# Two score buffers and a new order of steps in the attention stage of a two-layer hybrid decoder kernel

## The chip, the cores and the metric

The kernel runs on one core of one Trainium2 chip, in a single launch. The metric is device time in microseconds (us), as the median over runs. Engines are named as in the profile: PE (TensorE), DVE (VectorE), ACT (ScalarE), POOL (GpSimd), SP (SyncE, here the issuer of most DMAs).

## What is computed

Two layers, each over 512 prompt tokens, 16 learned meta tokens and 8 sample tokens (536 columns). A layer normalizes its input, makes one wide projection, and feeds two branches that are merged, projected and followed by a SwiGLU FFN. The change touches only the stage where two pieces run side by side.

The first is the prompt's sparse attention (8 query heads, 4 key heads, width 64). The choice of keys has by then been made and stands as an additive mask:

```python
s = jnp.einsum('btngd,btknd->btngk', qg, k_sel.astype(jnp.float32)) * (HEAD_DIM ** -0.5)
s = jnp.where(valid[:, :, None, None, :], s, -jnp.inf)
p = jax.nn.softmax(s, axis=-1)
o = jnp.einsum('btngk,btknd->btngd', p, v_sel.astype(jnp.float32))
```

The second is a gated linear recurrence (4 heads, key and value width 128):

```python
scores = jnp.einsum('bthk,bshk,btshk->bths', q, k, decay)
o = jnp.einsum('bths,bshv->bthv', scores, v) + jnp.einsum('bthk,bhkv->bthv', q * jnp.exp(b), S0)
S = jnp.exp(b_last)[..., None] * S0 + jnp.einsum('bshk,bshv->bhkv', k * jnp.exp(b_last[:, None] - b), v)
```

The decay between two positions of a chunk is handled by seven levels of halving (halves of 64, 32, ... 1): at each level the scores between an early and a late half are a plain product of exponentially scaled keys and queries.

## The kernel before, in words

Every engine has a queue of its own, written out by hand in program order; a wait at the head of a queue holds everything behind it. Semaphores carry the hand-overs.

The attention is cut into 17 blocks (`BLK`): a block is a row tile `j` of up to 128 queries and, for `j` below 4, one head pair `n2`; block 3 holds the last 16 rows of all heads. A block has 128, 256, 384, 512 or (block 3) 528 keys (`WIDTH`), and two streams `s`, one for each head of the pair. The steps of one block `b` are:

- `qk(b)` on PE: scores into the PSUM tile `acc[s]`.
- `att_scores(b)` on DVE (line 2484): mask added, scaled, the row's extreme into `row_st`, result into the SBUF tile `E[:, s]`.
- `att_exps(b)` on ACT (line 1721): exponential in place, the row sum into `row_st`.
- the reciprocal on DVE (line 2493), which waits for both exponentials.
- the scaling in `att_probs(b)` on ACT (line 1729), in place.
- `turn(b)` on PE (line 1143; in the rows it is the helper `transpose`, line 785): transposes of `E` into the PSUM tile `work[0]`. It waits for the scaling, for the copies out of `work[0]` of the block before, and for `pv_drained` of the block before, because `pv` writes the same bank.
- two copies into `pT` on ACT (line 1735), in the second half of `att_probs(b)`.
- `pv(b)` on PE (line 1159): product with the values. It waits for the copies.
- `att_drain(b)` on ACT (line 1635): the result out of `work[0]`.

`E` holds one block, so `att_scores(b)` waits for `turn(b - 1)`.

Beside the blocks, tables (`PE_AHEAD`, `PE_AMID`, `PE_BEHIND` and the same for ACT and DVE) set steps of the recurrence to block numbers. A level `lev` runs so: `diff` on DVE (lines 2392 and 2394), `exp` on ACT (line 1650), `product` on DVE (lines 2401 and 2403), then two groups of eight products on PE (line 1211): `("level", lev, 0)` and `("level", lev, 1)`. Both use the whole PSUM tile `work[1]`, so the second waits until DVE has taken the first out of it with `scores` (line 2373). Levels 0 to 6 stand at blocks 4, 6, 7, 9, 10, 12 and 13; their first products ahead, their second ones amid. Later steps are `key_exp` and `query_exp` on ACT (lines 1665 and 1672), `decayed_keys` and `decayed_queries` on DVE (lines 2410 and 2418), and from block 14 on the chunks' `decayed`, `rec_out`, `state` and the samples' `rank1`.

The order of one pass `block` of the loop, before:

- PE: steps ahead; `qk(block + 1)`; `turn(block)`; steps amid; `pv(block)`; steps behind.
- ACT: `att_exps(block)`; `att_drain(block - 1)`; steps ahead; scaling and copies of `block`; steps behind.
- DVE: `att_scores(block)`; steps ahead; reciprocal of `block`; steps behind.

The weight buffers `raw[2]` and `raw[3]` are `[128, 8, 128]`. From the end of the gate units (`UC`) until the output projection the units that use them load only the first four of the eight rows.

Of the kernel before, what the change touches and what calls it, by code (L numbers as in the profile page):

```python
# [76 lines left out]
def build(nc, t, out):  # L77
# [10 lines left out]
    P = 128  # L88
# [11 lines left out]
    ATT_SCALE = 64 ** -0.5  # L100
# [97 lines left out]
    with ctx:  # L198
# [54 lines left out]
        row_st = sb("row_st", [P, 2, 4])  # L253
# [181 lines left out]
        def short_turned(s):  # L435

            return pT[:, s, :, :].rearrange("p c t -> p (c t)")

# [341 lines left out]
        def _(pe):  # L780
# [17 lines left out]
            for L in range(DEPTH):  # L798
# [332 lines left out]
                def turn(block, s):  # L1131

                    n2, j = BLK[block]
                    ps = turn_tile_of(s)
                    if L * BLOCKS + block:
                        pe.wait_ge(turn_drained[s], L * BLOCKS + block)
                        wait(pe, "pv_drained", L, BLOCKS, block)
                    wait(pe, "probs", L, 2 * BLOCKS, 2 * block + s + 1)
                    hold(pe)
                    for c in range(j + 1):  # L1140
                        w = min(P, WIDTH[j] - c * P)
                        at = ps[0:w, c * P:c * P + P] if c < 4 else last_turn(s)
                        mm = transpose(at, E[:, s, c * P:c * P + w])
                    mm.then_inc(turn_filled[s], 1)
# [157 lines left out]
                qk(0)  # L1302
                for block in range(STEPS):
                    rec_steps(PE_AHEAD.get(block, ()))
                    if block < BLOCKS - 1:
                        qk(block + 1)
# [98 lines left out]
        def _(act):  # L1405
# [32 lines left out]
            for L in range(DEPTH):  # L1438
# [175 lines left out]
                so(act.activation(row_st[:, 0, 1:2], eps[:, 0:1], ACT.Exp))  # L1614
# [101 lines left out]
                def att_exps(block):  # L1716

                    w = WIDTH[BLK[block][1]]
                    for s in range(2):
                        act.wait_ge(qk_drained[s], L * BLOCKS + block + 2)  # L1720
                        act.activation(E[:, s, 0:w], E[:, s, 0:w], ACT.Exp, bias=row_st[:, s, 0:1],
                                       scale=-1.0, accum_out=row_st[:, s, 2:3]).then_inc(S["exps"], 1)

                def att_probs(block):

                    j, w = BLK[block][1], WIDTH[BLK[block][1]]
                    for s in range(2):
                        wait(act, "recips", L, BLOCKS, block + 1)
                        act.activation(E[:, s, 0:w], E[:, s, 0:w], ACT.Copy, scale=row_st[:, s, 3:4])\
                            .then_inc(S["probs"], 1)  # L1730
# [107 lines left out]
        def _(vec):  # L1838
# [28 lines left out]
            for L in range(DEPTH):  # L1867
# [603 lines left out]
                def att_scores(block):  # L2471
# [6 lines left out]
                    for s in range(2):  # L2478
                        vec.wait_ge(qk_filled[s], L * BLOCKS + block + 1)
                        ps = acc[s][:, :, :].rearrange("p a b -> p (a b)")  # L2480
                        if block:
                            vec.wait_ge(turn_filled[s], L * BLOCKS + block)
                        hold(vec)
                        vec.tensor_tensor_reduce(E[:, s, 0:w], ps[:, 0:w], mask, -ATT_SCALE, 3e38,
                                                 ALU.add, ALU.min, row_st[:, s, 0:1]).then_inc(qk_drained[s], 1)
# [152 lines left out]
```

## Time and profile before

| what | us |
|---|---|
| median of 3 runs | 2117.18 |
| range of the runs | 2116.33 to 2117.87 |
| the profiled execution | 2115.17 |
| its span, first to last instruction | 2113.4 |
| PE busy in the span | 1988.2 (94%) |
| DVE, ACT, POOL busy | 1201.4, 787.7, 761.9 |

The mean granted clock of TensorE is 0.978 of full speed. The stage that the change touches runs once in each layer, from about 411 to 551 us and from about 1446 to 1586 us of the span. A busy share of PE is an average: the long projections before and after the stage keep it near full, the stage itself does not. A row's start is in us from the start of the span.

### The profile page before, as it was taken

The numbers are of one execution on the slowest core, as the hardware profiler recorded it, in microseconds if no ns is written. First come the engines' busy times: TensorE is split into PE (matmuls) and PEld (weight loads), VectorE is DVE, ScalarE is ACT, GpSimd is POOL, SyncE is SP. The second block draws the span as 40 slices with busy tenths as digits, with TensorE's granted clock in tenths as the row PEclk, the third lists the DMA queues.
The fourth block names the chain that finished last, engine by engine and source line by source line (L and its number), as shares of the span: only waits on it lengthen the run. The fifth ranks groups of instructions, "written<-read, shape, count | busy, mean of one in ns | idle before, by whom it ended". The sixth has DMA issues, their size and how long they took to land.

```text
span 2113.4 us, 40129 instructions
## 1 busy us (share of the span) xinstructions
PE 1988.2 (94%) x15610; PEld 1888.3 (89%) x15610; DVE 1201.4 (57%) x2159; ACT 787.7 (37%) x1219; POOL 761.9 (36%) x414
## 2 busy tenths in 40 slices
PE   6999999888999999999999899998889999999998
PEld 5988899866789999999998889997668999999998
DVE  4477788676566442154337787985754654413433
ACT  4244222476324333222423342235742333322233
POOL 2633347200134344443455223650002444344333
PEclk9999999999999999999999999998998999999999
DMA  5232235202322322322341323541033322223322
GB/s 156 93 90 61 71 117 170 86 1 80 114 85 84 96 86 75 98 88 75 95 140 62 82 59 83 154 126 54 1 107 107 105 86 86 79 88 99 89 71 79
DMA packets 309375, 189.18 MB, mean 90 GB/s; under 512 B 15905, under 2 KB 295553, under 8 KB 308225
## 3 DMA queue, kind: packets, MB, share of 16 engines
q1 hardware_dynamic: 299616, 160.51, 26.3%
q0 software_dynamic: 4224, 16.78, 2.3%
q10 hardware_dynamic: 5408, 10.16, 1.4%
q8 instruction: 85, 1.39, 0.3%
q14 instruction: 42, 0.34, 0.1%
HBM read 167.47 MB, written 18.10 MB: 88 GB/s over the span
## 4 chain that ended last, share of the span: by engine, by line
PE 66%; issue 22%; POOL 5%; DVE 4%; ACT 2%; DMA 1%; POOLq 0%; SPq 0%; DVEq 0%; ACTq 0%
PE acc L823 60%; POOL w_lo L680 4%; PE work L962 1%; POOL k_sel L746 1%; DVE std L1909 1%; PE work L785 1%; PE work L1065 1%; PE work L849 1%; PE work L1027 1%; PE work L911 1%; DMA cst<-in_constants_dram 0%; DVE idx_relu L1917 0%; ACT w_hi L1416 0%; DVE rnorm L1882 0%; PE work L984 0%
## 5 line engine op out<-in xcount | busy, mean ns | idle before, releaser
L680 POOL TENSOR_TENSOR w_lo<-raw,w_hi 128x1024 fp32r<-128x1024 f32 (+3 forms) x290 | 630.9, 2177 | 1229.6 <-ACT w_hi L1416 1229.2
L823 PE MATMUL acc<-normed,w_hi 128*128 128x268 f32 x5696 | 958.3, 290 | 6.3 <-POOL w_lo L680 2.8
L823 PEld LDWEIGHTS acc<-normed,w_hi 128*128 128x128 f32 x5696 | 801.7, 190 | 29.4 <-issue 21.0
L1416 ACT ACTIVATE w_hi<-raw 128x1024 fp32r<-128x1024 f32 (+1 forms) x290 | 293.2, 1012 | 938.7 <-PE acc L823 938.7
L823 PE MATMUL acc<-normed,w_lo 128*128 128x268 f32 x2848 | 585.8, 287 | 0.0
L823 PEld LDWEIGHTS acc<-normed,w_lo 128*128 128x128 f32 x2848 | 446.5, 189 | 0.0
L823 PE MATMUL acc<-hidden,w_hi 128*128 128x268 f32 x1408 | 231.5, 286 | 0.0
L823 PEld LDWEIGHTS acc<-hidden,w_hi 128*128 128x128 f32 x1408 | 197.0, 188 | 0.0
L823 PE MATMUL acc<-hidden,w_lo 128*128 128x268 f32 x704 | 144.1, 286 | 0.0
L2581 DVE TENSOR_TENSOR hidden<-act_f,hidden 128x536 f32 x44 | 93.2, 2119 | 50.7 <-ACT hidden L1809 50.7
L2574 DVE TENSOR_TENSOR silu<-silu,rnorm 128x536 f32<-128x536 f32 x44 | 83.3, 1894 | 59.2 <-ACT silu L1806 59.2
L823 PEld LDWEIGHTS acc<-hidden,w_lo 128*128 128x128 f32 x704 | 109.7, 188 | 0.0
L823 PE MATMUL acc<-merged,w_hi 128*128 128x268 f32 x512 | 84.7, 287 | 9.6 <-POOL w_lo L680 9.6
L2556 DVE TENSOR_TENSOR x<-acc,x 128x536 f32<-128x536 f32 x32 | 22.9, 717 | 112.4 <-PE acc L823 112.4
L2591 DVE TENSOR_TENSOR x<-acc,x 128x536 f32 x16 | 11.5, 716 | 125.6 <-PE acc L823 125.6
L823 PEld LDWEIGHTS acc<-merged,w_hi 128*128 128x128 f32 x512 | 71.7, 188 | 10.4 <-POOL w_lo L680 5.4
L2571 DVE TENSOR_TENSOR silu<-acc,rnorm 128x536 f32<-128x536 f32 x44 | 31.5, 717 | 84.7 <-PE acc L823 84.0
L2577 DVE TENSOR_TENSOR act_f<-acc,silu 128x536 f32<-128x536 f32 x44 | 31.5, 716 | 80.2 <-PE acc L823 80.0
L1211 PE MATMUL work<-X 128*128 128x128 f32 x448 | 61.6, 295 | 9.2 <-issue 8.9
L1211 PEld LDWEIGHTS work<-X 128*128 128x128 f32 x448 | 57.6, 208 | 13.3 <-issue 13.1
L1444 ACT ACTIVATE relu<-work 128x256 f32<-128x256 f32 (+4 forms) x66 | 31.6, 503 | 86.0 <-PE work L962 68.1
L785 PEld LDWEIGHTS work<-cst,E 128*128 128x128 f32 x176 | 19.7, 146 | 44.4 <-issue 43.7
(335 smaller groups left out, 2820.8 us busy)
## 6 DMA issues: line engine op xcount, KB each, us to landing
raw<-in_w_in_dram SPq DMA_DIRECT2D x90, 512.0 KB, 3.7
raw<-in_w_gu_dram SPq DMA_DIRECT2D x88, 512.0 KB, 3.7
raw<-in_w_down_dram SPq DMA_DIRECT2D x32, 384.0 KB, 3.3
raw<-in_w_down_dram SPq DMA_DIRECT2D x32, 320.0 KB, 3.0
gate_scratch<-gate_out ACTq DMA_DIRECT2D x32, 268.0 KB, 3.0
normed<-gate_scratch SPq DMA_DIRECT2D x4, 2144.0 KB, 10.0
raw<-in_w_o_dram SPq DMA_DIRECT2D x16, 512.0 KB, 4.0
raw<-in_w_pa_dram SPq DMA_DIRECT2D x16, 256.0 KB, 3.4
```

The costliest lines, as they stand in the source:

```text
L680: pool.tensor_tensor(w_lo[s][:, 0:kt, :], raw[slot][:, 0:kt, :], w_hi[s][:, 0:kt, :].bitcast(f32), ALU.subtract).then_inc(lo_done, 1)
L746: pool.indirect_dma_start(dst[:, i, :], None, rows, bass.IndirectOffsetOnAxis(row_idx[:, i:i + 1].bitcast(u32), 0))\
L785: return pe.transpose(dst, src, ident[0:k, 0:k])
L823: mm = pe.matmul(acc[o][:, half, 0:HT], w[s][:, k, :], mov[:, part, k0 + k, half * HT:(half + 1) * HT], start=start and n == 0, stop=stop ...
L1211: mm = pe.matmul(ps[:, m * P:(m + 1) * P], at[:, h, c * P:(c + 1) * P], at[:, h, c * P:(c + 1) * P], start=True, stop=True)
L1416: act.activation(w_hi[slot % 2][:, 0:kt, :], raw[slot][:, 0:kt, :], ACT.Copy).then_inc(hi_done, 1)
L1444: act.activation(dst, ps if src is None else src, func, **kw).then_inc(drained[slot_of(item)], 1)
L2556: TT(halves(x[:, k, :]), acc[i][:, :, 0:HT], halves(x[:, k, :]), ALU.add).then_inc(taken[i], 1)
L2571: TT(halves(silu[:, :]), acc[0][:, :, 0:HT], halves(rnorm[:, :]), ALU.mult).then_inc(taken[0], 1)
L2574: TT(silu[:, :], silu[:, :], rnorm[:, :], ALU.mult).then_inc(S["up_scaled"], 1)
L2577: TT(halves(act_f[:, :]), acc[1][:, :, 0:HT], halves(silu[:, :]), ALU.mult).then_inc(taken[1], 1)
L2581: TT(hidden[:, 1, ds(g, 1), :].rearrange("p a t -> p (a t)"), act_f[:, :], hidden[:, 0, ds(g, 1), :].rearrange("p a t -> p (a t)").bitcast ...
```

## The change

Scores and probabilities get a second buffer. `scores_of(block, s, lo, hi)` gives `E` for odd blocks, and for even blocks the upper four rows of `raw[2 + s]`, 512 columns wide; the 528 columns of block 3 are odd. `row_st` gets a second set as well. `att_scores(b)` now waits for `turn(b - 2)`.

The order of one pass is changed on three engines. PE: `turn(block)`; steps ahead; `qk(block + 2)`; steps amid; `pv(block)`; steps behind. ACT: `att_exps(block + 1)`; steps ahead; the copies of `block` (now `att_turned`); the scaling of `block + 1`; `att_drain(block)`; steps behind. DVE: `att_scores(block + 1)`; steps ahead; the reciprocal of `block + 1`; steps behind. Ahead of the loop stand `qk(0)` and `qk(1)` on PE, exponential and scaling of block 0 on ACT, and on DVE a wait for POOL's last reading of `raw[3]`, then `att_scores(0)`; block 0's reciprocal opens DVE's first pass.

```diff
+        def scores_of(block, s, lo, hi):
+
+            return E[:, s, lo:hi] if block % 2 else raw[2 + s][:, 4:8, :].rearrange("p k n -> p (k n)")[:, lo:hi]
...
-                        mm = transpose(at, E[:, s, c * P:c * P + w])
+                        mm = transpose(at, scores_of(block, s, c * P, c * P + w))
...
                 qk(0)
+                qk(1)
                 for block in range(STEPS):
-                    rec_steps(PE_AHEAD.get(block, ()))
-                    if block < BLOCKS - 1:
-                        qk(block + 1)
                     if block == 0:
                         wait_drained(pe, L, "sel_swap")
...
                     if block < BLOCKS:
                         turn(block, 0)
                         turn(block, 1)
+                    rec_steps(PE_AHEAD.get(block, ()))
+                    if block + 2 < BLOCKS:
+                        qk(block + 2)
                     rec_steps(PE_AMID.get(block, ()))
...
+                att_exps(0)
+                att_probs(0)
                 for block in range(STEPS):
-                    if block < BLOCKS:
-                        att_exps(block)
-                    if 0 < block <= BLOCKS:
-                        att_drain(block - 1)
+                    if block + 1 < BLOCKS:
+                        att_exps(block + 1)
                     rec_steps(ACT_AHEAD.get(block, ()))
                     if block < BLOCKS:
-                        att_probs(block)
+                        att_turned(block)
+                    if block + 1 < BLOCKS:
+                        att_probs(block + 1)
+                    if block < BLOCKS:
+                        att_drain(block)
                     rec_steps(ACT_BEHIND.get(block, ()))
...
-                        if block:
-                            vec.wait_ge(turn_filled[s], L * BLOCKS + block)
+                        if block >= 2:
+                            vec.wait_ge(turn_filled[s], L * BLOCKS + block - 1)
...
+                vec.wait_ge(lo_done, L * UNITS + UC + 15 + 5)
+                att_scores(0)
                 for block in range(STEPS):
-                    if block < BLOCKS:
-                        att_scores(block)
+                    if block == 0:
+                        att_recips(0)
+                    if block + 1 < BLOCKS:
+                        att_scores(block + 1)
                     rec_steps(DVE_AHEAD.get(block, ()))
-                    if block < BLOCKS:
-                        wait(vec, "exps", L, 2 * BLOCKS, 2 * block + 2)
-                        vec.reciprocal(row_st[:, :, 3], row_st[:, :, 2]).then_inc(S["recips"], 1)
+                    if block + 1 < BLOCKS:
+                        att_recips(block + 1)
                     rec_steps(DVE_BEHIND.get(block, ()))
```

## Rows read from the trace of the kernel before

**Rows 1.** Stretches: length, then each engine's busy us (instructions), PEclk, DMA share, GB/s

```profile
411.10:550.90 139.80, 112.97 (x923) 89.86 (x923) 95.94 (x215) 88.13 (x217) 1.71 (x2) 0.92 0.19 58
1446.00:1585.80 139.80, 113.57 (x920) 89.59 (x919) 95.11 (x214) 87.82 (x217) 1.18 (x1) 0.92 0.19 58
446.99:513.59 66.60, 50.64 (x415) 40.41 (x414) 51.04 (x93) 47.09 (x123) 0.00 (x0) 0.93 0.08 23
1484.33:1548.82 64.49, 49.16 (x416) 38.28 (x415) 50.49 (x92) 47.19 (x123) 0.00 (x0) 0.97 0.08 20
```

**Rows 2.** Waits, 409 to 551: who for whom, us, times, longest

```profile
PE work L785 <- ACT E L1729: 13.8, 8, 3.3
...
PE work L1159 <- ACT pT L1735: 4.0, 8, 0.7
```

**Rows 3.** Timeline of PE, layer 0: start, us, what, [idle before <-releaser]

```profile
415.25 0.60 PE L785 MATMUL work<-cst,K 128*8 128x128 f32 x4
...
446.99 1.09 PE L1159 MATMUL work<-pT,tok 128*64 128x128 f32 x16
...
470.12 1.61 PE L1159 MATMUL work<-pT,tok 128*64 128x128 f32 x16 [0.73 <-ACT pT L1735]
471.66 3.13 PE L1211 MATMUL work<-X 128*128 128x128 f32 x16
...
475.92 1.95 PE L1211 MATMUL work<-X 128*128 128x128 f32 x16
477.80 0.44 PE L1159 MATMUL work<-pT,tok 128*64 128x128 f32 x4
...
513.59 1.12 PE L1159 MATMUL work<-pT,tok 128*64 128x128 f32 x8
```

**Rows 4.** Groups by line and shape, 411 to 551: count, busy us, mean ns, idle before

```profile
L1650 ACT ACTIVATE X<-X 128x1056 f32<-128x1056 f32 x8 | 9.1, 1133 | 0.0
...
L1721 ACT ACTIVATE E<-E,row_st 128x512 f32<-128x512 f32 x8 | 5.7, 713 | 0.5 <-DVE row_st L2484 0.5
...
L2403 DVE TENSOR_TENSOR X<-X,K 128x1056 f32<-128x1056 f32 x4 | 5.0, 1251 | 0.0
...
L1665 ACT ACTIVATE X<-proj_rec 128x128 f32<-128x128 f32 x16 | 5.0, 394 | 0.0
...
L1735 ACT ACTIVATE pT<-work 128x512 f32<-128x512 f32 x8 | 4.6, 596 | 4.5 <-PE work L785 4.5
...
L1635 ACT ACTIVATE proj_att<-work 128x128 f32<-128x128 f32 x16 | 4.3, 266 | 1.9 <-PE work L1159 1.8
...
L1721 ACT ACTIVATE E<-E,row_st 128x256 f32<-128x256 f32 x8 | 4.0, 499 | 0.0
```

**Rows 5.** Timeline of DVE, layer 0, columns as in Rows 3

```profile
413.72 1.48 DVE L2336 TENSOR_SCALAR K<-proj_rec 128x536 f32<-128x536 f32 x4
...
416.43 0.17 DVE L2493 RECIPROCAL row_st<-row_st 128x2 f32<-128x2 f32 x1 [0.69 <-ACT E L1721]
...
417.88 0.40 DVE L2484 CUSTOM_DVE_ANT_0 E<-acc,sc 128x256 f32<-128x256 f32 x1
...
478.02 0.70 DVE L2373 COPY_PREDICATED Asc<-level_mask,work 128x512 f32<-128x512 uint8 x1 [0.96 <-PE work L1211]
...
503.75 1.29 DVE L2373 COPY_PREDICATED Asc<-level_mask,work 128x512 f32<-128x512 uint8 x1
```

**Rows 6.** DMA issues of the whole span: KB each, median us to landing

```profile
normed<-gate_scratch SPq DMA_DIRECT2D x4, 2144.0 KB, 10.0
...
s<-in_state_rec_dram SPq DMA_DIRECT2D x8, 512.0 KB, 4.1
```

**Rows 7.** Stretches chosen for PE's granted clock, columns as in Rows 1

```profile
419.10:422.60 3.50, 3.48 (x16) 3.29 (x16) 2.42 (x10) 1.97 (x7) 0.00 (x0) 0.53 0.38 98
...
507.00:511.70 4.70, 1.38 (x10) 0.51 (x9) 4.39 (x5) 1.19 (x5) 0.00 (x0) 0.98 0.70 191
511.70:514.60 2.90, 2.88 (x16) 2.17 (x16) 1.38 (x5) 1.84 (x5) 0.00 (x0) 0.50 1.06 341
```

More of the change, by code:

```diff
@@ L252, in build @@
         sel_o = sb("sel_o", [P, 2, NB, 4])
-        row_st = sb("row_st", [P, 2, 4])
+        row_st = sb("row_st", [P, 2, 2, 4])
         base = (nc.sbuf_base + 63) // 64 * 64
@@ L1612, in _ @@
                     behind(n + 8)
-                so(act.activation(row_st[:, 0, 1:2], eps[:, 0:1], ACT.Exp))
+                so(act.activation(row_st[:, 0, 0, 1:2], eps[:, 0:1], ACT.Exp))
                 for e in range(2):
@@ L1720, in att_exps, with att_turned @@
                         act.wait_ge(qk_drained[s], L * BLOCKS + block + 2)
-                        act.activation(E[:, s, 0:w], E[:, s, 0:w], ACT.Exp, bias=row_st[:, s, 0:1],
-                                       scale=-1.0, accum_out=row_st[:, s, 2:3]).then_inc(S["exps"], 1)
+                        at, st = scores_of(block, s, 0, w), row_st[:, block % 2, s, :]
+                        act.activation(at, at, ACT.Exp, bias=st[:, 0:1], scale=-1.0, accum_out=st[:, 2:3])\
+                            .then_inc(S["exps"], 1)
                 def att_probs(block):
+                    w = WIDTH[BLK[block][1]]
+                    for s in range(2):
+                        at = scores_of(block, s, 0, w)
+                        wait(act, "recips", L, BLOCKS, block + 1)
+                        act.activation(at, at, ACT.Copy, scale=row_st[:, block % 2, s, 3:4]).then_inc(S["probs"], 1)
+                def att_turned(block):
                     j, w = BLK[block][1], WIDTH[BLK[block][1]]
[L1727 to L1730, printed above, removed]
                     for s in range(2):
@@ L2480, in att_scores, with att_recips @@
                         ps = acc[s][:, :, :].rearrange("p a b -> p (a b)")
-                        if block:
-                            vec.wait_ge(turn_filled[s], L * BLOCKS + block)
+                        if block >= 2:
+                            vec.wait_ge(turn_filled[s], L * BLOCKS + block - 1)
                         hold(vec)
-                        vec.tensor_tensor_reduce(E[:, s, 0:w], ps[:, 0:w], mask, -ATT_SCALE, 3e38,
-                                                 ALU.add, ALU.min, row_st[:, s, 0:1]).then_inc(qk_drained[s], 1)
+                        vec.tensor_tensor_reduce(scores_of(block, s, 0, w), ps[:, 0:w], mask, -ATT_SCALE, 3e38,
+                                                 ALU.add, ALU.min, row_st[:, block % 2, s, 0:1])\
+                            .then_inc(qk_drained[s], 1)
+                def att_recips(block):
+                    st = row_st[:, block % 2, :, :]
+                    wait(vec, "exps", L, 2 * BLOCKS, 2 * block + 2)
+                    vec.reciprocal(st[:, :, 3], st[:, :, 2]).then_inc(S["recips"], 1)
+                vec.wait_ge(lo_done, L * UNITS + UC + 15 + 5)
+                att_scores(0)
                 for block in range(STEPS):
-                    if block < BLOCKS:
-                        att_scores(block)
+                    if block == 0:
+                        att_recips(0)
+                    if block + 1 < BLOCKS:
+                        att_scores(block + 1)
                     rec_steps(DVE_AHEAD.get(block, ()))
-                    if block < BLOCKS:
-                        wait(vec, "exps", L, 2 * BLOCKS, 2 * block + 2)
-                        vec.reciprocal(row_st[:, :, 3], row_st[:, :, 2]).then_inc(S["recips"], 1)
+                    if block + 1 < BLOCKS:
+                        att_recips(block + 1)
                     rec_steps(DVE_BEHIND.get(block, ()))
```

## The prediction, made before the result was known

> **What bounds the kernel now.** I read the stretches of the span first. The stage appears in both layers with the same length, 139.8 us, and there PE is busy for only 113.0 and 113.6 us of it, DVE for about 95, ACT for about 88 [rows 1]. No engine is full. The reader is to see in this that the stage is bound by the chain between the engines, not by any one of them: some 27 us a layer in which PE waits. Since PE goes straight from the stage into the merge's projections, I take a microsecond there as one of the total.
>
> The waits come next. The largest of PE is for the scaled probabilities: 13.8 us in 8 waits, the longest 3.3 us; then 4.0 us in which `pv` waits for the copies [rows 2]. These are what the second buffer addresses. The timeline of PE then gives a clock for the whole stage: `pv(4)` starts at 446.99 and `pv(14)` at 513.59, 66.6 us for ten passes; the same stretch of the second layer takes 64.5 us [rows 1, 3]. I cost the change mostly by this stretch, because in it blocks and levels share every queue.
>
> **What goes.** With scores, exponential and reciprocal of block b+1 done during pass b, `turn(b)` should find its probabilities ready. That is worth at most the 13.8 us of the waits, and 4.0 us more if the copies too are always covered by the products and scores that now stand between `turn` and `pv` [rows 2]: 17.8 us a layer. Nothing is computed more or less: the same 17 blocks, and both buffers are SBUF tiles of the same type, so instructions keep their durations. The wait for POOL's last reading of `raw[3]` costs nothing if POOL has finished the gate units' low parts before the stage, which it must have for PE's last gate unit to run.
>
> **What comes in its place: a loop.** In program order of the changed kernel, ACT drains `pv(b-1)`, then does the steps behind pass b-1 (a level exponential), then `att_exps(b+1)`. DVE's reciprocal of b+1 waits for that, and behind it in DVE's queue stand the steps behind pass b: the level's two products (or a difference) and the first `scores`. PE's second eight level products wait for these `scores`, and `pv(b)` stands behind them on PE. So `pv(b)` cannot start until a chain has run that begins with `pv(b-1)`. Before, this loop was open at two places: `att_exps(b)` stood ahead of the drain of b-1, and the steps behind a pass stood ahead of that pass's drain.
>
> The chain has a price from rows. Means: drain 0.27, level exponential 1.13, one exponential 0.50 (256 keys) to 0.71 (512), DVE product 1.25 (the decayed keys are two more of that size), copies 0.60 each at 512 keys [rows 4]; a `scores` 0.70, at late levels up to 1.29 [rows 5]; eight products of a level in 1.95 us at full clock, `pv` 0.44 to 1.09 [rows 3]. Rows of one engine overlap by about 0.1 us, and I put 0.1 us for each hand-over. Pass 9, from the start of `pv(8)` to that of `pv(9)`: `pv` 1.0, drain with hand-overs 0.45, exponential 1.0, two exponentials 1.0, reciprocal 0.1, two products 2.3, `scores` 0.65, hand-over 0.1, second products 1.95: 8.55 us, against 477.80 - 470.12 = 7.68 before [rows 3]. A pass without levels has a shorter chain on ACT alone, since the copies now stand behind `att_exps(b+1)` and the level exponential ahead. Pass 5: `pv` 1.05, drain 0.45, exponential 0.95, two exponentials 1.0, exponential 1.0, copies 0.45, hand-over 0.1: 5.0 us. Pass 13 is the worst: `pv` 1.05, drain 0.45, eight key exponentials 2.35 (0.39 each, overlapped), two exponentials 1.0, four short ones 0.8 (an estimate, half of the 1.57 of four long ones), decayed keys on DVE 2.45, `scores` 1.1 of 1.29 overlapped, hand-over 0.1, products 1.95: 11.25 us [rows 3 to 5].
>
> Passes 5 to 14 come to 5.0, 8.3, 7.5, 5.15, 8.55, 7.05, 5.45, 10.1, 11.25 and 4.65 us in this way: 73.0 us. Before it is 66.6 and 64.5, mean 65.5: +7.5 us a layer. Between passes PE also waits for the drain ahead of `turn(b)`, some 0.5 us, but that lies inside the chain. Bounds: 0.4 us less a pass gives +3.5; ACT or DVE late by 0.3 us more a pass gives +10.5.
>
> **The start.** DVE's order is now scores 0, reciprocal 0, scores 1, keys. The keys ran from 413.72 in the gap ahead of the reciprocal at 416.43 [rows 5]; now they stand behind it and behind scores 1 (two of 0.40, overlapped, 0.7 us), and end at about 418.7 instead of 415.2. PE's transposes of the samples' keys, at 415.25 [rows 3], wait for them, and `turn(0)` behind them. That is about 2.3 us late, and the later copies of `v_turn`, behind the drain of block 3 on ACT, hold the first level products to about 442.8. The waits for probabilities that go in passes 1 to 4 pay for most of it: I put `pv(4)` at 447.65, +0.7. Bounds: -2 (all of the late keys hidden) to +3 (none).
>
> **The end.** After `pv(14)` the attention has two blocks left and PE is filled by the chunks. One `qk` that stood behind `pv(14)` is already done (1.05), and the rest is as before: -1.4, bounds -2 to +1. The state loads on SP wait for the last level products and so are issued about 9 us later; they land 4.1 us after issue, and the first use is some 10 us on. The gate return takes 10.0 us and is read only behind the stage [rows 6]. Both stay hidden.
>
> **PE's clock.** In stretches behind low activity PE is granted half of its speed, 1.2 of 2.4 GHz: 0.50 behind a stretch with 1.38 us busy of 4.70, 0.53 early in the stage, 1.00 elsewhere [rows 7]. A level's eight-product group is then 3.13 instead of 1.95 us [rows 3]. My passes stand at full clock except for the first diagonal; the measured ones have such spells in them. The chain leaves PE idle for 2 us or more in passes 5, 8, 11, 12 and 13, so spells remain, partly hidden where the first products have slack. I add 1.7 us a layer, bounds -2 (fewer spells than now) and +6 (every idle pass followed by one, unhidden).
>
> **The sum.** 7.5 + 0.7 - 1.4 + 1.7 = 8.5 us a layer, 17 us for two. The profiled execution took 2115.17 us, so 2132.2; the median of the runs is 2.0 us higher, so 2134.2, and I predict 2134.
>
> **Rivals.** First, faster: the waits for probabilities go and no chain takes their place, because ACT gets its drain and exponential done beside PE's products and DVE's reciprocal is never late. Price: 13.8 us a layer, 2090 us; half of it, 2103. It decides where a pass's chain falls below the passes of now, so about 0.75 us a pass shorter than I sum. For it speaks that ACT and DVE each have 44 and 52 us idle a layer [rows 1]; against it, that idle time stands at the heads of queues, where order counts. The Trainium skill speaks for this rival: Perfetto Trace Analysis, Identifying Performance Opportunities, says that the same gap repeating on the engine that should be full can mean too few buffers for the next tile, and a second buffer is what this change gives. By that rule the time is this rival's; the rows bear it out as far as the gap does repeat, 8 times. Chance 0.16.
>
> Second, even: the new waits equal the 17.8 us that go, 2113 to 2121. It needs the chain at my lower bound (+3.5) and fewer slow spells (-2). Chance 0.11.
>
> Third, much slower: same chain, but each idle pass drops PE's clock and the slow products lie on the chain: +6 for +1.7, and +10.5 for +7.5, so up to 2149 us. Chance 0.10.
>
> **How the numbers follow.** The forecast, 2122 to 2145, has 0.63. Measurement tells 0.2%, about 4.2 us, from no change, so slower takes forecast and third rival, 0.73; same 0.11; faster 0.16. The range 2110 to 2148 takes in the even case, the least of the gains and nearly all of the third; it leaves out most of the faster case.
>
> **What would show it.** Right: PE's wait at `turn` for the scaling nearly gone, or turned into one for ACT's drain (line 1635 of before); new waits of PE at the second level products, 1 to 4 us, in passes 6, 7, 9, 12 and 13, and at `pv` for the copies in 5, 8 and 11, 2 to 3 us; ACT and DVE with the same busy time; `pv(4)` to `pv(14)` at 70 us or more in both layers; the keys on DVE behind the first reciprocal. Wrong: that stretch at or below 65 us, or the second level products starting without a wait, which would mean that the chain has slack which I did not see.

## The result, and the profile after

The changed kernel takes 2139.83 us (median of six runs, 2130.29 to 2141.82) against 2117.52 us (2112.35 to 2120.24) for the kernel before, run beside it: the ratio is 1.0098, with a 95% interval of 1.0076 to 1.0119. It is slower by 1%, and the predicted 2134 us lay 6 us under it. The six runs of the changed kernel lie in two groups, two at 2130.3 and 2130.5 us with a mean granted clock of 0.971 and 0.972, and four from 2138.9 to 2141.8 us with 0.963 to 0.966. The profiled execution is one of the four (2138.86 us); it has a span of 2137.1 us, 23.7 us more than that of before.

First the stretches of after, with the columns of [rows 1]: both stages from the first scores to the output projections (155.49 us against 139.72 between the same events before, and 149.57 against 140.21), then `pv(4)` to `pv(14)` in both layers.

```profile
410.62:566.11 155.49, 124.36 (x923) 99.93 (x923) 95.93 (x215) 85.29 (x217) 1.67 (x2) 0.82 0.17 53
1459.01:1608.58 149.57, 117.29 (x922) 93.72 (x922) 95.92 (x215) 85.32 (x217) 1.68 (x2) 0.87 0.18 54
450.59:524.66 74.07, 54.11 (x415) 43.45 (x415) 48.78 (x87) 46.08 (x122) 0.00 (x0) 0.88 0.05 13
1498.71:1572.80 74.09, 53.91 (x415) 43.19 (x415) 48.78 (x87) 46.10 (x122) 0.00 (x0) 0.88 0.05 13
```

The stages lengthened by 15.8 and 9.4 us, together 25.1, which is all of the difference of the spans and 1.4 us more. The reader is to see that the long middle is the same in both layers to 0.02 us, and that DVE and ACT are busy for about as long as before: nothing more is computed, the time is in waiting and in PE's clock (0.88 against 0.93 and 0.97). Of the 25.1 us PE is idle for 10.4, and for 14.7 it is busy with the same products at a lower clock. Whether a slow product costs time depends on whether the next link waits for it, and that is not read from these sums.

Now the waits of the first stage, which answer to [rows 2] (who for whom, us in total, times, longest).

```profile
ACT proj_att L1640 <- PE work L1163: 34.8, 10, 7.1
...
DVE row_st L2506 <- ACT raw L1727: 12.5, 8, 3.2
...
PE work L1163 <- ACT pT L1745: 8.4, 6, 3.1
PE work L1215 <- issue: 7.9, 6, 4.2
...
PE work L789 <- issue: 4.2, 10, 0.4
```

The change did what it says. The 13.8 us in which `turn` waited for the scaling are gone; what is left at `turn` (line 789) is 10 waits of 0.4 us, and three for the drain of 1.6 us together. But three waits grew. ACT stands in front of its drain (line 1640) for 34.8 us, DVE in front of its reciprocals (2506) for 17.9 us, 12.5 of them in the row above, and PE in front of `pv` (1163) and of the level products (1215) for 16.3 us. Before, in the same stage, it was

```profile
DVE row_st L2493 <- ACT E L1721: 7.1, 6, 2.6
...
PE work L1211 <- issue: 4.0, 5, 1.3
...
ACT proj_att L1635 <- PE work L1159: 1.8, 3, 1.0
```

and 4.0 us in front of `pv` [rows 2]. PE's timeline of after, columns as in [rows 3], shows where.

```profile
455.31 0.44 PE L1163 MATMUL work<-pT,tok 128*64 128x128 f32 x4 [1.79 <-ACT pT L1745]
...
468.97 2.02 PE L1215 MATMUL work<-X 128*128 128x128 f32 x16 [1.22 <-issue]
...
475.90 1.09 PE L1163 MATMUL work<-pT,tok 128*64 128x128 f32 x16 [1.98 <-ACT pT L1745]
...
477.91 3.33 PE L1215 MATMUL work<-X 128*128 128x128 f32 x16
...
482.49 2.02 PE L1215 MATMUL work<-X 128*128 128x128 f32 x16
484.45 0.44 PE L1163 MATMUL work<-pT,tok 128*64 128x128 f32 x4
...
496.96 0.88 PE L1163 MATMUL work<-pT,tok 128*64 128x128 f32 x12 [3.07 <-ACT pT L1745]
...
516.27 3.75 PE L1215 MATMUL work<-X 128*128 128x128 f32 x16 [4.19 <-issue]
```

One pass can be followed through three engines. `pv(8)` starts at 475.90 above. ACT, same columns:

```profile
477.03 0.28 ACT L1640 ACTIVATE proj_att<-work 128x128 f32<-128x128 f32 x1 [0.65 <-PE work L1163]
477.20 1.08 ACT L1655 ACTIVATE X<-X 128x1056 f32<-128x1056 f32 x1
478.18 0.50 ACT L1727 ACTIVATE raw<-raw,row_st 128x256 f32<-128x256 f32 x1
...
478.67 0.49 ACT L1727 ACTIVATE raw<-raw,row_st 128x256 f32<-128x256 f32 x1
...
479.49 0.91 ACT L1736 ACTIVATE raw<-raw,row_st 128x256 f32<-128x256 f32 x2
484.93 0.28 ACT L1640 ACTIVATE proj_att<-work 128x128 f32<-128x128 f32 x1 [4.54 <-PE work L1163]
```

and DVE:

```profile
479.29 0.17 DVE L2506 RECIPROCAL row_st<-row_st 128x2 f32<-128x2 f32 x1 [1.05 <-ACT raw L1727]
479.37 1.24 DVE L2415 TENSOR_TENSOR X<-X,proj_rec 128x1056 f32<-128x1056 f32 x1
480.53 1.25 DVE L2417 TENSOR_TENSOR X<-X,K 128x1056 f32<-128x1056 f32 x1
481.70 0.70 DVE L2387 COPY_PREDICATED Asc<-level_mask,work 128x512 f32<-128x512 uint8 x1
```

Drain at 477.03, level exponential, exponentials, reciprocal at 479.29, two products, `scores` up to 482.40, second level products at 482.49, `pv(9)` at 484.45: every link begins within 0.2 us of the end of the one ahead of it. Then ACT, having done all that its queue holds for the pass by 480.4, stands idle for 4.54 us in front of the next drain. That is the loop.

### The profile page after: what moved, and what is told of

Read it like the earlier page. It is cut to its first block, busy times and chain, and to the rows that moved or that the text cites. A ratio compares the mean times of both kernels' runs of the same rounds, so it can differ in the third digit from the quotient of the medians.

```text
span 2137.1 us, 40129 instructions
## 1 busy us (share of the span) xinstructions
PE 2002.7 (94%) x15610; PEld 1902.3 (89%) x15610; DVE 1201.9 (56%) x2159; ACT 781.9 (37%) x1219; POOL 761.2 (36%) x414
## 4 chain that ended last, share of the span: by engine, by line
PE 65%; issue 23%; POOL 5%; DVE 4%; ACT 2%; DMA 1%; POOLq 0%; SPq 0%; DVEq 0%; ACTq 0%
PE acc L827 59%; POOL w_lo L684 4%; PE work L966 1%; POOL k_sel L750 1%; DVE std L1923 1%; PE work L789 1%; PE work L853 1%; PE work L1031 1%; PE work L1069 1%; PE work L915 1%; DVE idx_relu L1931 0%; ACT w_hi L1421 0%; DMA cst<-in_constants_dram 0%; DVE rnorm L1896 0%; PE work L988 0%
## 5 line engine op out<-in xcount | busy, mean ns | idle before, releaser
L1215 PEld LDWEIGHTS work<-X 128*128 128x128 f32 x448 | 64.0, 228 | 23.6 <-issue 23.6
L1215 PE MATMUL work<-X 128*128 128x128 f32 x448 | 67.4, 314 | 16.3 <-issue 16.0
L1874 DVE TENSOR_TENSOR std<-std,sq 128x536 f32<-128x536 f32 x29 | 57.1, 1970 | 0.8 <-ACT sq L1431 0.6
```

Source lines behind the costliest of these rows:

```text
L1215: mm = pe.matmul(ps[:, m * P:(m + 1) * P], at[:, h, c * P:(c + 1) * P], at[:, h, c * P:(c + 1) * P], start=True, stop=True)
L1874: TT(std[:, :], sq[:, 0, :] if k == 1 else std[:, :], sq[:, k % 2, :], ALU.add)\
```

## The experiments

T1 is the prediction's theory: the loop of ACT and DVE around `pv` sets the passes. The rivals are that PE's clock carries the loss, that PE's new order does, or that the buffer itself does. All times are medians beside runs of the kernel before, of which the median was 2116.1 to 2117.8 us in the four sets. "Start" is from the stage's first scores to `pv(4)`, "middle" `pv(4)` to `pv(14)`, "end" from there to the first output projection.

| kernel | us | ratio to before (95%) | start, two layers | middle | end |
|---|---|---|---|---|---|
| before | 2117.5 | 1 | 35.86, 38.80 | 66.60, 64.49 | 37.26, 36.92 |
| after | 2139.8 | 1.0098 (1.0076 to 1.0119) | 39.97, 39.70 | 74.07, 74.09 | 41.45, 35.78 |
| drain late | 2114.0 | 0.9987 (0.9971 to 1.0002) | 39.45, 39.50 | 66.12, 66.08 | 34.29, 34.28 |
| drain behind | 2114.9 | 0.9985 (0.9962 to 1.0007) | 38.43, 36.88 | 64.78, 65.94 | 41.18, 34.57 |
| reciprocal late | 2129.4 | 1.0058 (1.0036 to 1.0081) | 39.30, 42.06 | 70.53, 69.87 | 36.67, 35.98 |
| buffer only | 2117.6 | 1.0003 (0.9987 to 1.0020) | 36.17, 37.49 | 66.62, 67.92 | 37.26, 37.28 |
| extra work on the loop | 2142.1 | 1.0119 (1.0092 to 1.0146) | 39.88, 39.71 | 78.90, 78.12 | 36.13, 36.24 |
| extra work off the loop | 2134.3 | 1.0085 (1.0058 to 1.0113) | 39.76, 39.97 | 74.79, 74.93 | 36.25, 36.24 |
| keys first | 2131.9 | 1.0083 (1.0055 to 1.0111) | 35.92, 36.41 | 74.66, 74.24 | 41.17, 36.02 |
| drain late, keys first | 2114.1 | 0.9988 (0.9974 to 1.0001) | 39.25, 39.40 | 66.26, 66.26 | 34.21, 34.28 |
| three moves | 2120.9 | 1.0019 (1.0001 to 1.0037) | 35.83, 35.60 | 71.10, 71.19 | 36.72, 37.34 |
| three moves, copies first | 2143.3 | 1.0141 (1.0100 to 1.0182) | 36.29, 36.15 | 71.01, 70.97 | 48.39, 48.37 |
| behind, keys, copies first | 2121.7 | 1.0025 (1.0013 to 1.0037) | 36.14, 36.28 | 66.67, 66.73 | 41.52, 41.58 |
| late from block 3, keys first | 2110.9 | 0.9974 (0.9962 to 0.9986) | 38.77, 35.28 | 66.67, 66.26 | 36.60, 36.49 |

### The loop cut at the drain

The changed kernel with ACT's drain behind the next pass's exponentials:

```diff
                     if block + 1 < BLOCKS:
                         att_exps(block + 1)
+                    if 0 < block <= BLOCKS:
+                        att_drain(block - 1)
                     rec_steps(ACT_AHEAD.get(block, ()))
...
-                    if block < BLOCKS:
-                        att_drain(block)
                     rec_steps(ACT_BEHIND.get(block, ()))
```

> The changed kernel, with one move on ScalarE: the drain of a block's output products goes from behind the scaling of the next block to behind the next pass's exponentials. The loop of the prediction (output products, drain, level exponential, exponentials of the block after next, reciprocal, VectorE's products and differences, second level products, next output products) is then open at the drain, and the second buffer stays. Theory T1 (the loop sets the passes 5 to 14): pv(4) to pv(14) falls from 74.1 us to 58 to 65 us in both layers, ScalarE's 34.8 us of waits for output products go nearly to nothing, and the time is 2102 to 2117 us. Rival C (TensorE's clock carries most of the loss, the loop is only its neighbour): the middle falls by less than 3 us a layer and the time is 2133 to 2142 us. Rival P (TensorE's own new order, the turn ahead of the recurrence products, costs the time): the middle stays at 72 us or more, 2133 to 2142 us.

2113.97 us: 25.9 us under the changed kernel by one move on one engine, with the buffer and PE's order left as they are. The middle fell by 8.0 us in both layers, to 66.1, just above the 58 to 65 that T1 gave. Its waits in the first middle:

```profile
PE work L789 <- ACT proj_att L1640: 6.7, 2, 3.5
ACT proj_att L1640 <- PE work L1163: 6.6, 6, 1.9
...
PE work L1215 <- issue: 2.1, 3, 0.9
```

In the changed kernel's middle ACT waited 31.2 us at the drain; here 6.6. PE's order as the cause falls with this run. In the middle the clock's share is small: 0.92 here, 0.88 there, PE busy 51.7 us against 54.1 for the same products, so at most 2.4 of the 8.0 us, of which 1.7 is one group of products at half clock (below). The 8.0 us are not spread evenly: pass 13 alone gives 5.0 of them (12.97 to 7.93 us), pass 14 gives 1.6. Nor are they all of the 25.9: the two ends are 8.7 us shorter together, and there PE is busy for 8.6 us less with the same products, at a granted clock of 0.97 against 0.79 and 0.93. So about a third of what the time fell is the clock at the ends, which T1 had not forecast; why it was higher there isn't shown. The time doesn't go below that of before by more than can be told. The longest of PE's waits that are left is that of `turn` for the late drain, twice, 6.7 us in all: the next pass's exponentials stand ahead of the drain in ACT's queue, and they themselves wait for DVE's scores, 9.2 us in this middle.

### The drain behind the level exponential only

```diff
-                    if block < BLOCKS:
+                    if block >= BLOCKS - 1 and block < BLOCKS:
                         att_drain(block)
                     rec_steps(ACT_BEHIND.get(block, ()))
+                    if block < BLOCKS - 1:
+                        att_drain(block)
```

> The changed kernel, with the drain of a block's output products moved behind the level exponential and the other steps behind of the same pass, instead of ahead of them; the exponentials of the block after next still come behind the drain. So level exponentials no longer wait for output products, but the exponentials and the reciprocals behind them still do. Theory T1: of the loop only the branch by the reciprocal is left (VectorE's queue: reciprocal, then products and differences); the middle falls from 74.1 us to 63 to 70 us a layer, time 2117 to 2132 us, clearly above the kernel in which the drain goes behind the exponentials. Rival X (only the level exponential behind the drain matters, not the exponentials and the reciprocal): the same time as that kernel, within 4 us. Rivals C and P (clock, TensorE's order): 2133 to 2142 us.

2114.85 us (2107.56 to 2126.39), the median within 1 us of that of the late drain. T1 expected the time to lie clearly above, since the reciprocals still come behind the drain; that fell. The middle, 64.8 and 65.9 us, is inside the 63 to 70 that T1 gave; it was the late drain that fell short of its own range. DVE's waits in the first middle:

```profile
DVE row_st L2508 <- ACT E L1727: 3.3, 1, 3.3
DVE row_st L2508 <- ACT raw L1727: 2.3, 5, 0.9
```

5.6 us, against 13.6 in the same stretch of the changed kernel (8.4 and 5.2). But the loop is not open. Pass 9 of this kernel, from `pv(8)` at 472.35, is still the same series (rows of ACT, DVE and PE):

```profile
473.70 0.27 ACT L1640 ACTIVATE proj_att<-work 128x128 f32<-128x128 f32 x1
...
474.98 0.17 DVE L2508 RECIPROCAL row_st<-row_st 128x2 f32<-128x2 f32 x1 [0.29 <-ACT raw L1727]
...
477.38 0.69 DVE L2389 COPY_PREDICATED Asc<-level_mask,work 128x512 f32<-128x512 uint8 x1
...
478.17 2.02 PE L1215 MATMUL work<-X 128*128 128x128 f32 x16 [0.53 <-issue]
480.12 0.44 PE L1163 MATMUL work<-pT,tok 128*64 128x128 f32 x4
```

Drain, exponentials, reciprocal, products, `scores`, second products, `pv(9)`, as before the move; only the level exponential (1.08 us above) now runs ahead of the drain. The pass takes 7.77 us instead of 8.55, and in the kernel before it took 7.68. The expectation had treated the level exponential and the reciprocal as two branches. They are links of one series, as in the prediction's sum, and taking one link out makes the ten passes together about as short as they were before the change.

### The reciprocal behind the products

```diff
-                    if block + 1 < BLOCKS:
-                        att_recips(block + 1)
                     rec_steps(DVE_BEHIND.get(block, ()))
+                    if block + 1 < BLOCKS:
+                        att_recips(block + 1)
```

> The changed kernel, with VectorE's reciprocal of the next block moved behind the products and differences of the same pass. VectorE's 17.9 us of waits for exponentials a layer then no longer stand ahead of the level products' inputs; the level exponential on ScalarE still stands behind the drain. Theory T1: the branch by the reciprocal goes, that by the level exponential stays; the middle falls by 3 to 8 us a layer, time 2122 to 2134 us. The scaling comes later by the products, which may take some of it back where the scaling's turn is short of time: then 2134 to 2140 us. Rival X (only the level exponential behind the drain matters): no change, 2137 to 2142 us. Rivals C and P: 2135 to 2142 us.

2129.43 us, 10.4 under the changed kernel; the middle falls by 3.5 and 4.2 us, inside T1's range. The rest of the 10.4 us is in the start and the end, which move both ways (table). So this link counts as well, but cutting it leaves drain and level exponential ahead of the products. Pass 13, whose chain runs from the drain over eight key exponentials, stays at 12.96 and 12.73 us.

### The second buffer alone

The kernel before with every other block's scores in the second buffer, the second `row_st` and the wait for POOL that this needs, and nothing else; the scores wait for the turn of two blocks ago.

```diff
-                        if block:
-                            vec.wait_ge(turn_filled[s], L * BLOCKS + block)
+                        if block >= 2:
+                            vec.wait_ge(turn_filled[s], L * BLOCKS + block - 1)
```

> The kernel before with nothing but the second buffer: scores of every other block in the other tile, row_st twice, and the scores wait for the turn of two blocks ago instead of the last one. All orders on TensorE, ScalarE and VectorE are those of before. T1 (the second buffer by itself neither costs nor gives; the orders do): 2113 to 2119 us, and the turn's 13.8 us of waits for the scaling stay within 3 us. Rival S (sharing the one buffer held the stage up): 2095 to 2110 us, with those waits gone. Rival M (the second tile costs by itself, other work on its memory): 2122 us or more.

2117.63 us, ratio 1.0003: no difference. PE's waits at `turn`, first stage:

```profile
PE work L789 <- ACT raw L1735: 7.9, 5, 3.3
PE work L789 <- ACT E L1735: 4.7, 3, 2.2
```

Together 12.6 us, where [rows 2] have 13.8. The buffer alone doesn't end the turn's wait; it ends with the new orders, which need the buffer. This also answers the prediction's first rival: the Trainium skill, Perfetto Trace Analysis, Identifying Performance Opportunities, says that a gap that repeats on the engine that should be full can mean too few buffers for the next tile. Here a gap repeated 8 times, and a second buffer left it where it was.

### The price of the loop, measured

Four one-column copies on ACT in each pass of blocks 4 to 13, into cells that nobody reads. On the loop they stand behind the wait for `pv`:

```diff
                     wait(act, "pv_filled", L, BLOCKS, block + 1)
+                    if 4 <= block < 14:
+                        for i in range(4):
+                            act.activation(row_st[:, i // 2, i % 2, 1:2], cst[:, i:i + 1], ACT.Copy)
```

and off the loop the same three lines stand ahead of it.

> The changed kernel with four one-column copies added on ScalarE in each of the passes of blocks 4 to 13, behind the wait for the block's output products and ahead of their drain. They write cells that nobody reads. The shortest copies of the trace (128x4) start 0.10 to 0.13 us after one another and take 0.20 us, so four cost some 0.4 to 0.8 us a pass. Theory T1 (drain, then exponentials and level exponential, then products is the loop that sets these passes): each pass of the middle grows by about what the copies take, 4 to 8 us a layer, time 2147 to 2156 us. Rivals (the loop doesn't set the passes; TensorE's order or clock does): the copies go into idle time of ScalarE (it is busy 46 of 74 us there), 2138 to 2143 us.

> The same four copies a pass on ScalarE, ahead of the wait for the block's output products. ScalarE does the same work in the same order as in the kernel with the copies behind that wait; only the wait stands on the other side. Theory T1: they run while ScalarE waits for the output products (31 us of such waits in the middle, 8 of 10 passes) and cost at most 0 to 1 us a layer: 2138 to 2144 us. Rival (any more work on ScalarE counts, for it is the bound): as much as the other kernel of the pair, 2147 us or more.

Timeline of ACT, first the kernel on the loop:

```profile
487.61 0.48 ACT L1635 ACTIVATE row_st<-cst 128x1 f32<-128x1 f32 x4 [4.71 <-PE work L1163]
488.00 0.26 ACT L1643 ACTIVATE proj_att<-work 128x128 f32<-128x128 f32 x1
```

and off it:

```profile
477.59 0.47 ACT L1634 ACTIVATE row_st<-cst 128x1 f32<-128x1 f32 x4
482.20 0.28 ACT L1643 ACTIVATE proj_att<-work 128x128 f32<-128x128 f32 x1 [4.15 <-PE work L1163]
```

On the loop the drain starts 0.39 us later, and ten passes should cost 3.9 us. The middle grew by 4.8 and 4.0 us. Off the loop the same copies ran inside the wait and the middle grew by 0.7 and 0.8. The times differ by 7.7 us, twice 3.9. Both absolute expectations were too high by some 4 to 5 us, and 2142.08 us by itself lies in the range that the rivals gave. I had put them on the changed kernel's median of 2139.8, but its runs lie between 2130.3 and 2141.8, and four copies took the lower end of 0.4 to 0.8 us. The comparison of the two stands on its own: ACT is busy 49.4 to 49.8 us of the middle in both, their ends are alike (36.1 to 36.3 us), and what stands behind the wait counts. By the pass, eight of the ten on the loop grew by 0.30 to 0.38 us in the first layer, pass 12 by 0.6 and pass 9, with slow products, by 1.4.

### The keys first

```diff
                     if block == 0:
+                        rec_steps(DVE_AHEAD.get(block, ()))
                         att_recips(0)
                     if block + 1 < BLOCKS:
                         att_scores(block + 1)
-                    rec_steps(DVE_AHEAD.get(block, ()))
+                    if block:
+                        rec_steps(DVE_AHEAD.get(block, ()))
```

> The changed kernel with VectorE's four key instructions of pass 0 moved ahead of the first reciprocal and the scores of block 1, as they stood ahead of the reciprocal before. Theory T1 for the start: in the changed kernel the keys' transposes on TensorE wait 2.7 us for VectorE, ahead of the first turn, and the first output products start 10.65 us after the stage's first scores instead of 7.05 us. With the keys first they start 7 to 9 us after them, and 1.5 to 3.5 us a layer is won if nothing later gives it back: 2133 to 2137 us. Rival (the start is bound by the scans and the level work behind it, and the wait is given back by block 4): 2138 to 2142 us, with pv(4) as late as now.

The samples' transposes on PE, in the changed kernel:

```profile
418.31 1.02 PE L789 MATMUL work<-cst,K 128*8 128x128 f32 x4 [2.72 <-DVE K L2350]
```

and with the keys first, where the stage began 0.2 us earlier:

```profile
415.21 1.06 PE L789 MATMUL work<-cst,K 128*8 128x128 f32 x4
416.50 0.74 PE L789 MATMUL work<-cst,raw 128*128 128x128 f32 x2 [0.23 <-ACT raw L1736]
...
418.75 0.70 PE L1163 MATMUL work<-pT,tok 128*64 128x128 f32 x4
```

`pv(0)` starts 8.31 us after the stage's first scores instead of 10.65, `pv(4)` 4.1 and 3.3 us sooner. 2131.86 us (2129.65 to 2139.54), 8 us under the changed kernel's median; but the runs of the two overlap, and the time by itself doesn't tell them apart. The start does, in both layers: it was set by the keys.

### Moves put together

> Both moves together: the drain behind the next pass's exponentials on ScalarE, and the keys ahead of the first reciprocal on VectorE. If the two are independent: 2114.0 us less what the keys' move gains alone, 2107 to 2111 us, below the kernel before. If the start is given back by block 4: 2112 to 2116 us.

2114.1 us: not a sum. The middle and the end are those of the late drain, but `pv(4)` comes at 39.3 and 39.4 us again. The gain at `pv(0)` (8.2 us) is lost in the next passes: `pv(1)` comes 7.9 and 8.6 us behind `pv(0)`, where with the keys' move alone it was 5.9.

Then three moves: the drain behind the level exponentials, the keys first, and from pass 4 on the late reciprocal (the first two edits as shown above).

```diff
-                    if block + 1 < BLOCKS:
+                    if block < 4:
                         att_recips(block + 1)
                     rec_steps(DVE_BEHIND.get(block, ()))
+                    if 4 <= block and block + 1 < BLOCKS:
+                        att_recips(block + 1)
```

> Three moves together on the changed kernel: the drain of a block's output products behind the level exponentials of its pass, VectorE's keys ahead of the first reciprocal, and from pass 4 on VectorE's reciprocal of the next block behind the products and differences of its pass. If theory T1 is right on all three (loop by the level exponential, loop by the reciprocal, late keys), the start to pv(4) takes 36 to 37 us, pv(4) to pv(14) 62 to 66 us, the end 34 to 37 us, and the time is 2102 to 2111 us. If the reciprocal's branch no longer sets anything once the level exponential is ahead of the drain: middle 64 to 66 us, 2107 to 2113 us. If the late reciprocal makes the next turn late: middle 66 us or more, 2113 to 2120 us.

2120.91 us, 1 us above the third of the cases named. The start is the 36 us expected, but the middle is 71.1 us, 5 to 6 more than with the drain behind the level exponential and the reciprocal in its old place. ACT's waits in the first middle:

```profile
ACT raw L1736 <- DVE row_st L2508: 9.7, 5, 3.7
ACT E L1736 <- DVE row_st L2508: 9.6, 4, 4.0
```

ACT stands 19.3 us at the scaling, with the level exponential and the drain queued behind it. The move that helped while the drain stood ahead harms once the drain stands behind.

Two more, the first with the three moves, the second with the reciprocals in the changed kernel's place, and both with ACT's copies ahead of the steps ahead:

```diff
-                    rec_steps(ACT_AHEAD.get(block, ()))
                     if block < BLOCKS:
                         att_turned(block)
+                    rec_steps(ACT_AHEAD.get(block, ()))
```

> The three moves, and on ScalarE the copies of the turned probabilities ahead of the steps that stand ahead of them (the level exponentials of passes 4, 5, 8 and 11 among them). In the kernel with the drain behind the level exponentials the output products wait 3.8 us a layer for these copies, 2.0 at most, in passes 5, 8 and 11. T1: those waits go, 1 to 4 us a layer less than with the three moves alone if TensorE has nothing else to wait for; 0 if the second level products then wait for the later exponential instead.

> As the kernel with the three moves and the copies first, but with the reciprocals where the changed kernel has them, ahead of the products and differences. It tells what the late reciprocal is worth when the drain no longer holds the level exponential up: T1 expects 1 to 4 us a layer more than with the late reciprocals, for VectorE's waits for the exponentials (5.6 us in the middle) stand ahead of the products again; if the reciprocal's branch doesn't count any more, the same within 2 us a layer; if the late reciprocal harms the turn, less.

2143.26 and 2121.65 us. The copies first won nothing in the middle (71.0, as with the three moves) and the end is 11 us a layer longer. Most of that is PE's clock: 0.71 there against 0.93 and 0.91 with the three moves, and PE busy 43.3 us for the same products instead of 33.6 and 34.0. What brought the clock down isn't shown; waits grew as well. In the end of layer 0 of the second of these kernels ACT waits 9.2 us in front of the copies, with the output drains behind them; 4.4 us in the second layer of the kernel with the drain behind alone.

```profile
ACT pT L1745 <- PE work L789: 9.2, 2, 7.1
```

On the reciprocal the second kernel settles the sign: with it in its old place the middle is 66.7 us, 4.3 less than with the late one. T1 had expected the other sign.

Last, the keys first, and the late drain from block 3 on alone:

```diff
+                    if 4 <= block <= BLOCKS:
+                        att_drain(block - 1)
                     rec_steps(ACT_AHEAD.get(block, ()))
...
-                    if block < BLOCKS:
+                    if block < 3:
                         att_drain(block)
```

> The keys ahead of the first reciprocal on VectorE, and the late drain on ScalarE from block 3 on alone: blocks 0 to 2 are drained where the changed kernel drains them. With the late drain in every pass the keys' gain was given back in passes 0, 1 and 3 (pv(4) 39.3 us after the stage's start; 36.2 us where only the keys were moved). If the late drains of the first passes were what gave it back: start to pv(4) 36 to 37 us, pv(4) to pv(14) 66 us, the end 34.3 us, 3 us a layer less than with both moves everywhere, 2105 to 2110 us, below the kernel before. If the level work behind pass 3 gives it back all the same: 2111 to 2116 us.

2110.89 us, ratio 0.9974 (0.9962 to 0.9986): below both kernels, by 5.2 us under that of before. Start and middle of layer 1 are as expected (35.28 and 66.26 us); in layer 0 `pv(4)` comes at 38.77, and the end takes 36.5 instead of 34.3 us in both, so that the time lies between the two ranges of the expectation. This is the best that these moves made of the change: a quarter of a per cent.

## Why the prediction was right, point by point

**What goes.** Right. Of the 13.8 us of waits for probabilities nothing is left at `turn` but 0.4 us each time and 1.6 us for the drain. Only half right for the copies: the 4.0 us were to be covered, and became 8.4.

**The loop.** Right, and to the size. The passes 5 to 14 were put at 5.0, 8.3, 7.5, 5.15, 8.55, 7.05, 5.45, 10.1, 11.25 and 4.65 us; measured in layer 0: 4.72, 8.22, 7.39, 4.98, 8.55, 7.09, 5.42, 10.03, 12.97 and 4.70. Nine of ten lie within 0.3 us. The runs show the cause and not only the fit: with the drain moved 8.0 us a layer go, with one link taken out pass 9 is 0.78 us shorter, and 0.39 us put into the loop cost 0.30 to 0.38 us in eight passes of ten.

The expectations of the runs were less exact than the sum. They took the level exponential and the reciprocal behind the drain for two branches; the run with the drain behind the level exponential shows the one chain that the prediction had added up, shorter by a link. And a loop opened at the drain was to bring the middle to 58 to 65 us; at 66.1 the drain that comes late holds up `turn` instead.

**Pass 13** is the exception, 12.97 for 11.25. It weighs most, too: in layer 0 it was 8.06 us before, so that it alone makes 4.9 of the 7.5 us by which the ten passes grew, 3.2 of them forecast. The row at 516.27 tells why: after a wait of 4.19 us the second products take 3.75 us where the others take 2.02. PE's granted clock there:

```profile
516.27:519.96 3.69, 3.69 (x17) 3.47 (x17) 0.90 (x5) 0.00 (x0) 0.00 (x0) 0.50 0.00 0
```

That is 1.2 GHz behind an idle stretch, and the 1.73 us it costs lie on the chain. The prediction's allowance for the clock, 1.7 us a layer, is met by this one group; since no row was given for its size, that it fits so closely is luck. In pass 9 the first products ran slow too (477.91, 3.33 us), but beside the chain: `scores` ended at 482.40 and the second products began at 482.49, so that spell was free. The spell of 3.13 us at 471.66 before [rows 3] was not wholly so: that pass took 7.68 us, and 6.82 in layer 1, where the same products took 2.05.

**The start** was the term mis-sized: +0.7 us, measured +4.1 and +0.9. The mechanism was the one named (keys behind the reciprocal and the scores of block 1, transposes behind a wait of 2.7 us, `turn(0)` behind them), but the waits that go in passes 1 to 4 were to pay for most of it. `pv(0)` came 3.6 us later after the stage's first scores (10.65 for 7.05), where 2.3 were summed. Up to `pv(3)` 1.5 us were won back (17.1 for 18.7), about the 1.6 that the sum had set against it; then the last pass of the start took 12.2 us for 10.1, at a clock of 0.72 against 0.83, PE busy 11.8 us instead of 10.1. The first level products, which the prediction put at about 442.8, start at 444.88. In layer 1 the kernel before had a spell of its own there, 12.3 us at 0.64, so that only 0.9 shows.

**The end**: -1.4 us, measured -1.1 in layer 1 and +4.2 in layer 0. Layer 1 is as predicted. In layer 0 the clock was low:

```profile
524.66:566.11 41.45, 38.90 (x231) 32.55 (x231) 20.04 (x55) 13.80 (x31) 0.00 (x0) 0.79 0.39 121
1572.80:1608.58 35.78, 33.23 (x230) 27.16 (x230) 20.03 (x55) 13.81 (x31) 0.00 (x0) 0.93 0.43 135
```

The same work, the same 2.55 us without work on PE, and 5.67 us more of PE busy at 0.79 than at 0.93.

**The sum**, on the profiled executions, two layers: start 1.4 predicted and 5.0 measured, middle with its clock 18.4 and 17.1, end -2.8 and 3.1; together 17.0 and 25.1. So the middle, on which the argument rested, was right, and the 8 us that are missing are the start (3.6) and the ends (5.9, by the slow one of layer 0), less 1.3 in the middle. The slow end has no term in the sum, and its cause stays open.

**The rivals.** Faster fell: ACT's and DVE's idle time did stand at the heads of queues (the 44 and 52 us are given the wrong way round: by [rows 1] ACT has 52 and DVE 44). Even fell: the chain came at its full price. Much slower didn't come, since in these two layers the slow products lay on the chain only once in ten passes.

**What would show it.** Right: the scaling's wait gone, the copies' waits in 5, 8 and 11 (1.79, 1.98, 3.07 us), the middle over 70 us in both layers, the keys behind the reciprocal, DVE as busy as before (95.9 us) and ACT nearly so (85.3 for 88.1). Partly: waits at the second products came in passes 7, 12 and 13 (1.22, 1.53, 4.19 us), hardly in 6 (0.20), and in 9 not at all, since PE's slow products filled it.

## What to carry to other kernels

A wait that repeats is not yet a want of buffers: try the buffer alone first, and read what stands ahead of the late instruction in its engine's queue. When work is pulled a pass ahead on in-order engines, write down for each engine what now stands behind the instruction that ends a pass (here the drain); if that work leads back to the same pass on another engine, its sum is the pass's length, and a sum of row means came within 0.3 us of it nine times in ten. Then move the instruction that closes the loop, or take a link out of it, and try moves together, since two that each gain alone can harm one another.

## What was not expected of the hardware

PE fell to half speed in a stretch in which it was busy all the time. The end of layer 0, cut by the granted clock, and the same pass of layer 1:

```profile
531.90:542.30 10.40, 10.38 (x53) 9.85 (x53) 1.55 (x3) 2.57 (x6) 0.00 (x0) 0.51 0.44 134
542.30:548.80 6.50, 6.15 (x48) 4.53 (x48) 4.40 (x13) 1.09 (x2) 0.00 (x0) 1.00 0.28 79
548.80:552.30 3.50, 3.50 (x19) 3.50 (x19) 0.00 (x0) 0.83 (x3) 0.00 (x0) 0.53 0.09 25
1580.00:1590.00 10.00, 9.94 (x65) 8.44 (x66) 4.11 (x13) 2.85 (x7) 0.00 (x0) 0.83 0.45 132
```

10.4 us at 1.2 GHz with 0.02 us idle, and 0.24 us the longest wait in the seven microseconds ahead; then full speed, then half again with no idle time at all. The passes 5 to 15, ahead of it, agree with those of layer 1 to 0.03 us each, and there the same work ran mostly at full clock. So the work of the stage alone doesn't tell where a spell falls. The kernel with the extra work off the loop ends in 36.2 us in both layers; that with the drain behind the level exponential in 41.2 in the first and 34.6 in the second. A spell or two of this size, more or fewer, would move the time by as much as the changed kernel's range of 2130 to 2142 us; what sets them off stays open.
